# Branch B of a hybrid encoder step: load order, form order and first output weights moved

### What is the reference?

```python
y_b = jax.nn.sigmoid(zm) * h_m.reshape(B, S, D_ML).astype(x.dtype)      # S = 1024 and 64 rows, D_ML = 2048
mix = jax.nn.sigmoid(ga) * (y_a @ wpa) + jax.nn.sigmoid(gb) * (y_b @ wpb)  # to D_MODEL = 1024
x = x + mix @ w_out                                                       # 1024 x 1024
hmlp = jax.nn.relu(rmsnorm(x, norm_mlp) @ w_up)
x = x + (hmlp * hmlp) @ w_down
```

### What was edited?

SyncE's queue issues the weights of unit 1 ahead of the first three row loads and their waits. In group 1 the high parts of the forms T1, T2, B21, T3, B22 and T4 are made one place earlier by ScalarE, and VectorE makes the low parts at other places too. The weights of unit 7's P7 and P3 go to two new buffers, so that the first two chunks of the output weights can be loaded and split while unit 7 runs. The first two output blocks are computed in halves: inner blocks 0 to 3 of both, then 4 to 7 of both; the other six keep their order in a loop of three.

```diff
--- before.py
+++ after.py
@@ -259,6 +259,9 @@
     ones = sb("ones", [P, P])
     eps_c = sb("eps_c", [P, 1])
     warm = sb("warm", [P, 1])
+    with ExitStack() as st:
+        b_hi4 = sb_in(st, "b_hi4", [P, CHUNK], F32R)
+        b_lo4 = sb_in(st, "b_lo4", [P, CHUNK], F32R)
     rstd2 = sb("rstd2", [P, COLS])
     rstd = rstd2[:, 0:COLS]
     cso = sb("cso", [P, 24, 6])
@@ -318,6 +321,8 @@
         b_hi3 = sb_in(st, "b_hi3", [P, CHUNK], F32R)
         b_lo3 = sb_in(st, "b_lo3", [P, CHUNK], F32R)
         sb_in(st, "gap9", [P, COLS - 2 * CHUNK])
+        with ExitStack() as st2:
+            b_lo5 = sb_in(st2, "b_lo5", [P, CHUNK], F32R)
         b_sum = sb_in(st, "b_sum", [P, CHUNK])
         b_hi2 = sb_in(st, "b_hi2", [P, CHUNK], F32R)
         b_lo2 = sb_in(st, "b_lo2", [P, CHUNK], F32R)
@@ -325,6 +330,8 @@
         sb_in(st, "gap10", [P, 2 * COLS - 4 * CHUNK])
         with ExitStack() as st2:
             t_sums = sb_in(st2, "t_sums", [P, 4, HB])
+        with ExitStack() as st2:
+            b_hi5 = sb_in(st2, "b_hi5", [P, CHUNK], F32R)
         b_raw22 = [sb_in(st, f"b_raw22_{j}", [P, CHUNK]) for j in range(2)]
         b_snap1 = sb_in(st, "b_snap1", [P, HB])
         b_snap2 = sb_in(st, "b_snap2", [P, HB])
@@ -389,8 +396,8 @@
         return ap.rearrange("p (a b) -> p a b", a=2)
 
     b_form = {B11: b_high[0], T1: b_high[1], T2: b_high[2], B21: b_low[0], B22: b_low[1], T3: b_low[2], T4: b_low[3]}
-    b_his = [w_hi[:, 0, :], w_hi[:, 1, :], b_hi2[:], b_hi3[:]]
-    b_los = [w_lo[:, 0, :], w_lo[:, 1, :], b_lo2[:], b_lo3[:]]
+    b_his = [w_hi[:, 0, :], w_hi[:, 1, :], b_hi2[:], b_hi3[:], b_hi4[:], b_hi5[:]]
+    b_los = [w_lo[:, 0, :], w_lo[:, 1, :], b_lo2[:], b_lo3[:], b_lo4[:], b_lo5[:]]
     b_pairs = [ps[:].rearrange("p a b -> p (a b)")[:, 1024 * j + 238:1024 * j + 238 + HB] for j in range(4)]
     b_snap4 = small[:, 0:HB]
     y_quarters = z_rows.rearrange("p a (b c) -> p (a b) c", b=2)
@@ -612,6 +619,11 @@
     def b_slot(q):
 
         return (q + 3) % 4
+
+    def b_weights(q):
+
+        last = (b_index(B_UNITS - 1, P7), b_index(B_UNITS - 1, P3))
+        return 4 + last.index(q) if q in last else b_slot(q)
 
     def b_lo_at(g, f, half):
 
@@ -738,37 +750,44 @@
         b_load(T3)
         sp.wait_ge(s_wlo, W_GB + 14)
         b_raw(raw12, 0, 1, r_raw12)
+        b_raw(b_raw22[1][:], 1, 3, r_raw22[1])
         sp.wait_ge(s_chunk, W_GB + 14)
         b_load(B22)
         b_load(T4)
-        sp.wait_ge(g_st, 16 * KB)
-        b_row_load(0)
-        sp.wait_ge(ao_st[0], 16 * KB // 2)
-        sp.wait_ge(ao_st[1], 16 * KB // 2)
-        b_row_load(1)
-        b_row_load(2)
         for t in range(1, B_UNITS + 1):
             if t < B_UNITS:
                 if t > 1:
                     sp.wait_ge(v_lo, b_index(t - 2, P4) + 1)
-                b_raw(b_raw22[t % 2][:], t, 3, r_raw22[t % 2])
+                    b_raw(b_raw22[t % 2][:], t, 3, r_raw22[t % 2])
                 sp.wait_ge(w_add, 4 * t - 1)
                 b_raw(raw11, t, 0, r_raw11)
                 sp.wait_ge(v_lo, b_index(t - 1, P7) + 1)
                 b_raw(b_raw21[:], t, 2, r_raw21)
                 sp.wait_ge(w_add, 4 * t)
                 b_raw(raw12, t, 1, r_raw12)
+            if t == 1:
+                sp.wait_ge(g_st, 16 * KB)
+                b_row_load(0)
+                sp.wait_ge(ao_st[0], 16 * KB // 2)
+                sp.wait_ge(ao_st[1], 16 * KB // 2)
+                b_row_load(1)
+                b_row_load(2)
             if t > 5:
                 n = t - 6
                 for k in range(4 * n + 3, min(4 * n + 7, 12)):
                     sp.wait_ge(f_row, k - 2)
                     b_row_load(k)
+        sp.wait_ge(w_add, 4 * B_UNITS - 1)
+        fetch(W_OUT, 0, D_OUT)
+        sp.wait_ge(w_add, 4 * B_UNITS)
+        sp.wait_ge(v_lo, b_index(B_UNITS - 1, P2) + 1)
+        fetch(W_OUT + 1, 1, D_OUT + KB)
         sp.wait_ge(s_mm, b_index(B_UNITS - 1, P2) + 1)
         for k in range(12, 16):
             b_row_load(k)
-
-        sp.wait_ge(w_add, 4 * B_UNITS)
-        with sp.Fori(0, KB // 2) as j:
+        fetch(W_OUT + 2, 0, D_OUT + 1)
+        fetch(W_OUT + 3, 1, D_OUT + KB + 1)
+        with sp.Fori(1, KB // 2) as j:
             for n in range(2):
                 for q in range(2):
                     fetch(4 * j + (W_OUT + 2 * n + q), q, 2 * j + (D_OUT + KB * n + q))
@@ -972,7 +991,7 @@
 
 
         def b_weight_lo(q, src):
-            s = b_slot(q)
+            s = b_weights(q)
             pool.wait_ge(v_hi, q + 1)
             nc.gpsimd.tensor_tensor(b_los[s], src, b_his[s].bitcast(F32), ALU.subtract).then_inc(v_lo, 1)
 
@@ -1021,7 +1040,7 @@
 
 
         for c in range(2):
-            pool.wait_ge(s_mm, b_index(B_UNITS - 1, (P7, P3)[c]) + 1)
+            pool.wait_ge(s_mm, (b_index(B_UNITS - 2, P4), b_index(B_UNITS - 1, P5))[c] + 1)
             split(c, W_OUT // 2, False)
 
         def out_chunks(i):
@@ -1392,7 +1411,7 @@
 
 
         def b_multiply(q, f, group):
-            s, out = b_slot(q), b_pairs[b_slot(q)]
+            s, out = b_weights(q), b_pairs[b_slot(q)]
             pe.wait_ge(v_lo, q + 1)
             for k in range(4):
                 if k % 2 == 0:
@@ -1435,11 +1454,19 @@
 
         pe.wait_ge(s_q, QUARTERS * B_UNITS - 1)
 
-        def wo(i):
+        for c in range(4):
+            half = c % 2
+            if c < 2:
+                pe.wait_ge(s_dr[half], (A_WO, B_WO)[half])
+            if c == 1:
+                pe.wait_ge(s_q, QUARTERS * B_UNITS)
+            for k in range(4):
+                weight_block(half, 4 * (c // 2) + k, KB - 1, W_OUT + c if k == 0 else None, half, k * P, k == 3, *A,
+                             before=lambda k: pe.wait_ge(s_nlo, KB + k + 1))
+        with pe.Fori(1, KB // 2) as i:
             for half in range(2):
                 pe.wait_ge(s_dr[half], (A_WO, B_WO)[half] + i)
-                product(half, full(W_OUT + 4 * i + 2 * half), *A, before=lambda k: pe.wait_ge(s_nlo, KB + k + 1))
-        loop(pe, KB // 2, wo)
+                product(half, full(W_OUT + 4 * i + 2 * half), *A)
 
 
 
@@ -1895,7 +1922,7 @@
         def b_weight_hi(q, src):
             if q >= 4:
                 act.wait_ge(s_mm, q - 3)
-            a(b_his[b_slot(q)], src, ACT.Copy, v_hi)
+            a(b_his[b_weights(q)], src, ACT.Copy, v_hi)
 
         act.wait_ge(g_u, 1)
         gate_store(0, EARLY_ROW, 1)
@@ -1952,24 +1979,24 @@
                     b_form_hi(1, B11)
                 act.wait_ge(s_mm, b_index(3, (P5, P6, P2)[step - 1]) + 1)
                 b_load((T1, T2, B21)[step - 1])
+                if step == 3:
+                    b_form_hi(1, T1)
             elif (t, step) == (3, 4):
                 act.wait_ge(s_mm, b_index(3, P7) + 1)
                 b_load(T3)
-                b_form_hi(1, T1)
+                b_form_hi(1, T2)
             elif (t, step) == (3, 5):
-                b_form_hi(1, T2)
+                b_form_hi(1, B21)
             elif (t, step) == (3, 6):
                 act.wait_ge(s_mm, b_index(3, P3) + 1)
                 b_load(B22)
-                b_form_hi(1, B21)
+                b_form_hi(1, T3)
             elif (t, step) == (4, 0):
                 act.wait_ge(s_mm, b_index(3, P4) + 1)
                 b_load(T4)
             elif (t, step) == (4, 1):
-                b_form_hi(1, T3)
+                b_form_hi(1, B22)
             elif (t, step) == (4, 2):
-                b_form_hi(1, B22)
-            elif (t, step) == (4, 3):
                 b_form_hi(1, T4)
 
         b_copy1(0)
@@ -2862,9 +2889,9 @@
 
         def b_step(t, step):
 
-            f = {(0, 1): B22, (0, 2): T4, (3, 1): B11, (3, 3): T1, (3, 4): T2, (3, 5): B21,
-                 (4, 1): T3, (4, 2): B22, (4, 3): T4}.get((t, step))
-            if f is not None:
+            made = {(0, 1): (B22,), (0, 2): (T4,), (3, 1): (B11,), (3, 3): (T1, T2), (3, 4): (B21,), (3, 5): (T3,),
+                    (4, 1): (B22,), (4, 2): (T4,)}
+            for f in made.get((t, step), ()):
                 b_form_lo(int(t > 0), f)
             if t >= 5 and step == 1:
                 mix_row(2 * (t - 5))
@@ -2947,7 +2974,7 @@
 
         def res_out(p):
             n, half = ROWS[p], p % 2
-            dve.wait_ge(s_chunk, W_OUT + 2 * p + 2)
+            dve.wait_ge(s_chunk, W_OUT + 2 * p + 2 + (p == 0))
             dve.wait_ge(g_in[half], 16 * (p // 2) + 16)
             whole = 2 * TW
             two = lambda ap: ap.rearrange("p (a b) -> p a b", a=2)
```

### What does the profiler show before the change?

How to read it: one execution, slowest core, us unless ns; L and a number is a source line. 1 busy time by engine, 2 the same in 40 slices (tenths; PEclk the granted TensorE clock), 3 DMA queues, 4 the chain that set the end, 5 groups by cost and what they waited for, 6 DMA issues and landing times.

```text
span 2161.5 us, 37718 instructions
## 1 busy us (share of the span) xinstructions
PE 2117.2 (98%) x14464; PEld 2090.9 (97%) x14464; DVE 1463.2 (68%) x1537; ACT 763.5 (35%) x1027; POOL 1249.5 (58%) x821
## 2 busy tenths in 40 slices
PE   9999999999999999999998998999999999999998
PEld 8999999999999999999998998999999999999988
DVE  6676777146787787797744288767876646458796
ACT  5443434113423423423323342234434434323342
POOL 3565564342653553464355786448787768678740
PEclk9999999999999999999999999999999999999999
DMA  3212113421322322222345244465445446526522
GB/s 134 69 55 71 57 55 106 149 89 49 113 68 80 99 92 84 69 99 82 117 166 185 88 173 146 143 215 186 168 169 181 150 172 242 189 96 251 183 70 83
DMA packets 120357, 269.93 MB, mean 125 GB/s; under 512 B 11808, under 2 KB 34464, under 8 KB 113984
## 3 DMA queue, kind: packets, MB, share of 16 engines
q1 hardware_dynamic: 75072, 125.81, 19.0%
q10 hardware_dynamic: 45184, 142.71, 17.8%
HBM read 188.09 MB, written 80.39 MB: 124 GB/s over the span
## 4 chain that ended last, share of the span: by engine, by line
PE 85%; POOL 6%; DVE 4%; issue 3%; DMA 1%; ACT 0%; POOLq 0%; SPq 0%; DVEq 0%; ACTq 0%
PE ps L1148 42%; PE ps L1456 24%; PE ps L1403 6%; PE ps L1553 4%; PE ps L1326 2%; POOL w_hi L922 2%; POOL w_lo L925 1%; PE ps L1360 1%; PE ps L1341 1%; PE ps L1363 1%; POOL t_sums L953 1%; DVE form_lo L2394 1%; DVE acc L2394 1%; PE ps L1368 1%; PE ps L1312 1%
## 5 line engine op out<-in xcount | busy, mean ns | idle before, releaser
L922 POOL TENSOR_TENSOR w_hi<-w_raw,ones 128x512 fp32r<-128x512 f32 x184 | 255.0, 1386 | 625.5 <-PE ps L1148 571.0
L1148 PE MATMUL ps<-u_hi,w_hi 128*128 128x364 f32 x1533 | 341.3, 331 | 9.3 <-issue 5.1
L1148 PE MATMUL ps<-u_hi,w_lo 128*128 128x364 f32 x1533 | 338.4, 329 | 0.0
L1148 PE MATMUL ps<-u_lo,w_hi 128*128 128x364 f32 x1533 | 337.9, 328 | 0.0
L925 POOL TENSOR_TENSOR w_lo<-w_raw,w_hi 128x512 fp32r<-128x512 f32 x184 | 306.3, 1665 | 14.4
L1148 PEld LDWEIGHTS ps<-u_hi,w_hi 128*128 128x128 f32 x1533 | 265.4, 188 | 13.9 <-issue 6.7
L1148 PEld LDWEIGHTS ps<-u_lo,w_hi 128*128 128x128 f32 x1533 | 266.6, 188 | 0.0
L1148 PEld LDWEIGHTS ps<-u_hi,w_lo 128*128 128x128 f32 x1533 | 266.5, 188 | 0.0
L1456 PE MATMUL ps<-form_hi,hi 128*128 128x272 f32 x784 | 162.3, 288 | 3.2 <-DVE form_lo L2394 1.9
L1456 PE MATMUL ps<-form_hi,w_hi 128*128 128x272 f32 x776 | 161.5, 289 | 1.9 <-DVE small L2394 1.2
L1456 PE MATMUL ps<-form_hi,lo 128*128 128x272 f32 x784 | 162.3, 288 | 0.0
(11 more groups left out here) (364 smaller groups left out, 4781.7 us busy)
## 6 DMA issues: line engine op xcount, KB each, us to landing
w_raw<-in_w SPq DMA_DIRECT2D x248, 256.0 KB, 2.6
form_lo<-hid_forms ACTq DMA_DIRECT2D x21, 1088.0 KB, 7.8
rstd<-in_w SPq DMA_DIRECT2D x50, 256.0 KB, 2.7
hid_forms<-acc ACTq DMA_DIRECT2D x12, 816.0 KB, 6.0
bc<-out_rows ACTq DMA_DIRECT2D x8, 1092.0 KB, 7.3
y_forms<-t_sums ACTq DMA_DIRECT2D x8, 1092.0 KB, 4.9
bform_lo<-y_forms SPq DMA_DIRECT2D x7, 1092.0 KB, 6.4
bform_lo<-y_forms ACTq DMA_DIRECT2D x7, 1092.0 KB, 5.9
```

Source lines behind the costliest of these rows:

```text
L922: nc.gpsimd.tensor_tensor(w_hi[:, c, :], w_raw[:, c, :], one, ALU.mult).then_inc(s_whi, 1)
L1148: mm = nc.tensor.matmul(slots[slot][:, t, :], w, r(k)[:, t * TW:(t + 1) * TW], start=(k == 0 and n == 0), stop=(k == last_k and n == 2))
```

### How long did it take before?

| what | value |
|---|---|
| time, median of 3 runs | 2159.07 us (2157.85 to 2160.92) |
| profiled execution | 2163.68 us, span 2161.5 us |
| TensorE busy (matmuls) | 2117.2 us, 98% of the span |
| VectorE busy | 1463.2 us, 68% |
| GpSimd busy | 1249.5 us, 58% |
| ScalarE busy | 763.5 us, 35% |
| mean granted TensorE clock | 0.994 |
| branch B's products (L1403) in the span | 1160.2 to 1344.0 us |

### What was expected?

TensorE was taken to bound the kernel, the change winning only idle stretches between its matmuls: 5.6 + 2.2 + 3.3 = 11.1 us, from 2159.07 to about 2148.0 us, range 2144.5 to 2154.0 us.

### Did it help?

Run time went down by 0.55%.

| | before | after |
|---|---|---|
| time, median of 5 runs | 2159.07 us | 2148.28 us |
| range | 2157.85 to 2160.92 us | 2146.51 to 2148.74 us |
| ratio, 95% interval | | 0.9945 (0.9931 to 0.9959) |
| span of the profiled execution | 2161.5 us | 2145.5 us |
| TensorE busy (matmuls) | 2117.2 us | 2111.9 us |

The kernel became 10.8 us faster by the medians, or 11.9 us (8.9 to 14.9) by the ratio. The two profiled spans differ by 16.0 us, more than that: the profiled execution of before (2163.68 us) was 4.6 us above its own median.

A forecast was written before the change was run, and what follows sets the result against it.

The forecast's parts named there:

- unit 1's late weights: Start of unit 1: weights issued ahead of the row loads land in time, so TensorE's whole 5.6 us idle stretch goes.
- the forms: Group 1: TensorE waits 3.7 us for low parts in three places; making forms a place earlier saves 2.2 us.
- the output projection: Start of the output projection: earlier GpSimd splits and blocks in halves together save 3.3 us.
- two of its three parts: Output projection's 3.3 us: 1.5 us off the first wait, 2.68 us wait hidden, about 0.9 us new wait at second block.
- this danger: Forms of group 1: VectorE is nearly full there, and T4's load may be the next to be late; 2.2 us counted.
- The first wait: The 7.36 us wait ahead of the output projection: low parts shorten from 1.7 to about 1.3 us each, saving 1.5 us.
- The second block: Output projection: the second block now waits about 0.9 us for the quarter VectorE made at 1358.06.
- The wait of 2.68 us for the seventh row: Output projection: the halves hide this wait behind work on rows 0 to 3.

### Why the forecast came out right, and which terms were mis-sized

The forecast was 2148.0 us, by three terms: 5.6 us for unit 1's late weights, 2.2 us for the forms, 3.3 us for the output projection. The measured time is 2148.28 us (0.9945, 0.9931 to 0.9959, of before). The main cause is the load order: with it alone the kernel took 7.6 us less than before, out of 11.9 for the whole change. The second is the output projection, 5.6 us alone. That the sum came so close is partly luck: the first term was too small by some 2 us, the second too large by 1.3 to 2.1, and these errors cancelled; the third, 3.3 us, lies within what was measured (3.2 to 8.0) though two of its three parts were wrong.

**Unit 1's weights: right mechanism, too small (5.6 forecast, 7.6 to 7.9 measured).** SyncE's queue works in order, so three row loads and their waits held back the weights of unit 1 until 1173 us; TensorE stood still for 5.62 us. With the load order alone changed the kernel took 0.9965 (0.9953 to 0.9977) of before, 7.6 us less, and the stretch of units 0 and 1 in the trace 34.80 instead of 42.67 us, which is all that the whole change gains there. The step that failed is that the idle time before the first matmul was taken as the whole price. Behind the stall the granted clock was 0.50 for 3.3 us, so pairs of matmuls took 0.66 us instead of 0.41. That can be worked out: nine pairs' starts took 3.91 us (1181.27 to 1185.18) instead of nine times 0.254, 2.29 us, so 1.6 us were lost, and 5.62 and 1.6 make 7.2 of the 7.9. But the clock is not a price of its own. With 20 small matmuls put into the idle stretch the clock stayed at 1.00 and the pairs took 0.41 us, and yet the two units took 42.60 us: TensorE met new waits of 0.20 us for GpSimd's low part and 0.95 us for VectorE. The late weights had put back ScalarE, GpSimd and VectorE too (ScalarE stood idle for 12.7 us until they came, GpSimd for 10.4, VectorE for 8.8), and their chain set the pace whichever way TensorE spent the time. (The Trainium skill, "TensorE: Matmul & The Clock Gate", Part 1, says that the slow clock is the default and activity releases it; the runs with and without the small matmuls agree.)

**The forms of group 1: too large (2.2 forecast, 0.1 to 0.9 measured).** TensorE waited 3.7 us for low parts of forms: 2.2 for T3's, in two pieces, and 1.5 for T4's. The forecast took T3's away and left T4's as it was. With the forms alone moved the kernel took 0.9997 (0.9988 to 1.0006) of before. Two steps failed. The first is that T4's wait would stay: it grew from 1.53 to 2.12 us, as VectorE works without a pause there (30.23 of 30.40 us), and an earlier high part from ScalarE doesn't give it a faster low part. The forecast named this danger and priced it too low. The second is the clock, which the forecast put at nothing. Behind the 2.12 us the granted clock fell to 0.50 for some 3 us, and TensorE took 7.92 us to its next product, where with the whole change, behind a wait as long, it stayed at 1.00 and took 6.88. So unit 2 to unit 7 took 116.38 us with the forms alone and 115.60 with the whole change, against 116.52 before: 0.1 us gained with the low clock, 0.9 without.

**The output projection: right direction, two of its parts wrong (3.3 forecast, 5.6 measured in time, 3.1 to 4.8 in the traces).** With only this part changed the kernel took 0.9974 (0.9963 to 0.9985) of before, 3.2 to 8.0 us less, so the forecast size is not ruled out.
- The first wait was to shrink by 1.5 us, since GpSimd's splits move away from VectorE's low parts. It shrank by 0.57 us (7.36 to 6.79). Four low parts took 5.86 instead of 6.83 us, a little over the 5.2 that were estimated, but the splits now meet VectorE's last sum before them, which takes 1.43 instead of 0.72 us. That leaves 0.3 us. The rest is that the first output matmul follows the end of VectorE's quarter by 0.05 us instead of 0.44, which goes with the first output blocks standing ahead of the loop. (The Trainium skill, "SBUF — State Buffer", section "Who interferes with whom", says that a VectorE instruction with two inputs in SBUF contends with a GpSimd one that reads SBUF; these durations agree.)
- The second block was to wait 0.9 us for VectorE. It doesn't: behind the idle 6.79 us the granted clock was half (0.50 from 1341.8 to 1345.6 us), the first two inner blocks took 2.90 and 2.26 us instead of 1.50, so TensorE reached the second block (1349.98 us) only after the quarter was done (1348.3 us). The trace of before shows the same: its fifth inner block starts at 1359.41 us, the quarter is done at 1358.78. The forecast counted with blocks at full clock.
- The wait of 2.68 us for the seventh row went, as forecast, but the halves were not needed for that. With the halves undone and the early splits kept there was no wait at the seventh row and one of 0.55 us at the eighth, without a low clock behind it, and the kernel took 0.9945 (0.9932 to 0.9958) of before, as the full change does. The early splits let VectorE start that row's low part 1.7 us sooner; TensorE also came to it 0.9 us later than before, behind a low clock that lasted longer. How the term divides stays open: in the traces the halves and the first blocks ahead of the loop are worth 1.9 us, of which 0.5 are that longer low clock, and the times resolve nothing of it.

The single parts add up to 13.8 us (7.6, 0.6, 5.6) by their ratios, the whole change to 11.9 us (8.9 to 14.9). The interval holds both, so whether the parts get in each other's way stays open.

### What carries over to other kernels?

In a queue that works in order, put the loads of the next unit of work ahead of loads that have slack and wait for something slow; their price is the delay of the whole chain of helper engines, which was more here (7.9 us) than the idle time before the first late matmul (5.6 us). Where an engine's row shows it at work without a pause, moving its inputs earlier only moves the wait; what can help is making its own instructions shorter, for instance by moving another engine's work out of their way. Look behind a wait as well as at it: a stretch at half clock that follows can take back what shorter waits gave. And before a difference between two profiled executions is explained, hold each against the median of its kernel, and stages with the same program against each other.

### What did the runs show of the hardware that was not expected?

- The same program gave different clocks behind the wait for the seventh row. After idle waits of 2.68 and 2.88 us (the kernel before, and with small matmuls at unit 1) the first inner block took 2.58 and 2.89 us instead of 1.50; after 1.82 and 1.97 us (load order alone, forms alone) 1.59 and 1.60. In the stage this is 55.7 to 55.8 us against 57.1 to 57.4.
- The length of the wait alone does not decide it. Behind waits of 2.10, 2.11 and 2.12 us for T4's low part, with the same program in that stretch, the clock stayed at 1.00 in one trace (the changed kernel) and fell to 0.50 for some 3 us in two (the changed kernel with its output blocks whole, and forms alone). It fell only after a little over 1 us of matmuls at full clock, and TensorE's next product came 1.0 us later than without it.
- Keeping TensorE busy through a stall kept the clock at 1.00 and gained nothing that could be measured (0.9993, 0.9984 to 1.0002), since other engines' work had been delayed by the same stall.
- One low part of the mixed rows on VectorE (128x1092) took between 1.28 and 2.36 us in the kernel before, and the long ones (2.13 to 2.36 us) lie beside GpSimd's splits.
